# Reordering the projections with rotary embedding and the recurrent readout so that TensorE issues the next block before the current one's post-processing

### Which function is being tuned?

```python
def apply_rope(x, cos, sin):
    ...
    x1, x2 = jnp.split(x, 2, axis=-1)
    return jnp.concatenate([x1 * cs - x2 * sn, x2 * cs + x1 * sn], axis=-1)

# inside chunk_gla, for each head and direction
    o = jnp.einsum('bnlhk,nbhkv->bnlhv', qc * jnp.exp(b), s_start)
    scores = jnp.einsum('bnihk,bnjhk->bnhij', qc * jnp.exp(b - b_ref), kc * jnp.exp(b_ref - b))
    scores = jnp.where(jnp.tril(...), scores, 0.0)
    o = o + jnp.einsum('bnhij,bnjhv->bnihv', scores, vc)
```

### What was edited?

`proj_fm` issues the matmuls of block bi + 1 before the post-processing of block bi. `raw` and `t1` become two buffers each, and the swap result alternates between `ps[2]` and `ps[3]`. The readout issues the scores and the mask of tile t + 1 before the three output matmuls of tile t; its buffers (`scm`, `ps[4:6]`, `ps[6:8]`) were already double. No arithmetic is added or removed.

```diff
 def proj_fm(C, k, dst, src, nk, w, col0, R, ps, rope=None, scale=None, tmp=None):
     T = C.T
-    for bi, (t0, n) in enumerate(TOKBLOCKS):
+
+    def mm_block(bi):
+        t0, n = TOKBLOCKS[bi]
         p = ps[bi % 2]
         ...
+
+    def post_block(bi):
+        t0, n = TOKBLOCKS[bi]
+        p = ps[bi % 2]
         if rope is not None and bi > 0:
             cos, sin, Pm = rope
-            raw, t1, p2 = tmp
+            raw, t1, p2 = tmp[0][bi % 2], tmp[1][bi % 2], tmp[2][bi % 2]
             ...
+    nb = len(TOKBLOCKS)
+    mm_block(0)
+    for bi in range(nb):
+        if bi + 1 < nb:
+            mm_block(bi + 1)
+        post_block(bi)
...
-            raw = C.sb([64, 512], BF16)
-            t1 = C.sb([64, 512], F32)
+            raw = [C.sb([64, 512], BF16) for _ in range(2)]
+            t1 = [C.sb([64, 512], F32) for _ in range(2)]
...
-                for t in range(2, NT_TILES):
+                def p2_scores(t):
                     pS = ps[4 + t % 2]
                     ...
+
+                def p2_readout(t):
+                    sc = scm[t % 2]
                     po = ps[6 + t % 2]
                     ...
+                p2_scores(2)
+                for t in range(2, NT_TILES):
+                    if t + 1 < NT_TILES:
+                        p2_scores(t + 1)
+                    p2_readout(t)
```

More of the change, by code:

```diff
@@ L829, in body_attn @@
                 for u in range(4):
-                    proj_fm(C, k, qk[u], hT, 8, wda, (u // 2) * 128 + (u % 2) * 64, 64, ps[0:2], rope=(cosD, sinD, P64), tmp=(raw, t1, ps[2]))
+                    proj_fm(C, k, qk[u], hT, 8, wda, (u // 2) * 128 + (u % 2) * 64, 64, ps[0:2], rope=(cosD, sinD, P64), tmp=(raw, t1, ps[2:4]))
                 proj_tm(C, vaug, hT, 8, wda, 256, 128, ps[0:2])
@@ L888, in body_attn @@
                                  reads=[rawf[c], g, rs], writes=[dst[t0 // 128 + j] for j in range(ntile)])
-            proj_fm(C, k, kr, hT, 8, wlat, 640, 32, ps[0:2], rope=(cosR, sinR, P32), tmp=(raw, t1, ps[2]))
+            proj_fm(C, k, kr, hT, 8, wlat, 640, 32, ps[0:2], rope=(cosR, sinR, P32), tmp=(raw, t1, ps[2:4]))
             qn = C.sb([128, NTOK], BF16)
@@ L903, in body_attn @@
                 proj_fm(C, k, qn, cqn, 3, qupb, h * 96, 64, ps[0:2])
-                proj_fm(C, k, qr, cqn, 3, qupb, h * 96 + 64, 32, ps[0:2], rope=(cosR, sinR, P32), tmp=(raw, t1, ps[2]))
+                proj_fm(C, k, qr, cqn, 3, qupb, h * 96 + 64, 32, ps[0:2], rope=(cosR, sinR, P32), tmp=(raw, t1, ps[2:4]))
                 proj_fm(C, k, kn, ckvn, 2, kvupb, h * 128, 64, ps[0:2])
```

### What does the profiler show before the change?

The page is one execution under the profiler, slowest core; times in us unless marked ns, Lnnn a source line. Parts: engine busy times, 40 slices in busy tenths (PEclk is TensorE's granted clock), DMA queues, the critical chain, the costliest instruction groups (busy, mean ns, idle before and its releaser), DMA issues.

```text
span 10884.4 us, 116511 instructions; the slowest of 8 cores (10773.3 to 10884.4 us)
## 1 busy us (share of the span) xinstructions
PE 6482.4 (60%) x37777; PEld 3674.4 (34%) x37777; DVE 3343.6 (31%) x5953; ACT 2035.8 (19%) x4188; POOL 926.0 (9%) x1139
## 2 busy tenths in 40 slices
PE   6465557764287777787563334333435776666767
PEld 1233222223174444444232222222124544444432
DVE  1422342223730000001374444444455100000036
ACT  0344334431010000000003323333110000000000
POOL 0000000000002222222000000000000122222200
PEclk9788878885597777777785556655657866776667
DMA  6000000022029999999521000000300799999961
GB/s 215 23 9 9 11 11 3 4 65 80 6 51 150 151 152 152 156 157 149 119 91 26 8 12 16 12 12 12 107 24 18 108 156 159 162 157 161 160 132 62
DMA packets 1096415, 889.29 MB, mean 82 GB/s; under 512 B 117862, under 2 KB 943110, under 8 KB 1095814
## 3 DMA queue, kind: packets, MB, share of 16 engines
q0 software_dynamic: 839568, 584.70, 39.9%
q1 hardware_dynamic: 142646, 159.56, 4.7%
q10 hardware_dynamic: 113616, 137.58, 4.4%
HBM read 1343.84 MB, written 98.28 MB: 132 GB/s over the span
## 4 chain that ended last, share of the span: by engine, by line
PE 35%; DMA 30%; DVE 18%; issue 9%; ACT 6%; DVEq 1%; ACTq 0%; POOL 0%; SPq 0%; POOLq 0%
DMA t<-wu 21%; PE p L1514 7%; PE p L1024 4%; DMA t<-xe_scr 4%; PE p L718 3%; ACT t L588 3%; PE p L581 2%; PE p L1504 2%; PE p L1501 2%; PE p L593 2%; PE p L545 2%; DVE t L1264 2%; PE p L1196 2%; DVE t L636 1%; DVE t L638 1%
## 5 line engine op out<-in xcount | busy, mean ns | idle before, releaser
L1501 PE MATMUL p<-t 128*128 128x288 bf16 (+1 forms) x5632 | 1056.1, 348 | 597.8 <-DMA t<-wg 345.0
L1504 PE MATMUL p<-t 128*128 128x288 bf16 (+1 forms) x5632 | 1077.1, 353 | 524.0 <-DMA t<-wu 524.0
L1507 DVE TENSOR_TENSOR t<-t,p 128x288 bf16<-128x288 f32 (+1 forms) x704 | 308.2, 438 | 2758.0 <-PE p L1504 2758.0
L1501 PEld LDWEIGHTS p<-t 128*128 128x128 bf16 x5632 | 661.1, 120 | 914.7 <-issue 676.4
L1504 PEld LDWEIGHTS p<-t 128*128 128x128 bf16 x5632 | 667.0, 121 | 838.6 <-issue 594.9
L1514 PE MATMUL p<-t 128*128 128x512 bf16 (+1 forms) x3520 | 883.0, 420 | 0.0
L1506 ACT ACTIVATE t<-p 128x288 f32<-128x288 f32 (+1 forms) x704 | 279.9, 398 | 2878.5 <-PE p L1501 2878.5
L588 ACT ACTIVATE t<-p 128x512 bf16<-128x512 f32 (+1 forms) x1184 | 681.7, 591 | 412.2 <-PE p L581 395.5
L581 PE MATMUL p<-t 128*128 128x512 bf16 (+1 forms) x1776 | 620.5, 415 | 2.4 <-DVE t L479 2.0
L1024 PE MATMUL p<-t 128*128 128x512 bf16 x2048 | 510.6, 418 | 173.5 <-DVE t L1030 109.7
L593 PE MATMUL p<-t 128*128 128x129 bf16 (+1 forms) x4672 | 453.3, 217 | 263.7 <-ACT t L588 175.6
(11 more groups left out here) (277 smaller groups left out, 6840.7 us busy)
## 6 DMA issues: line engine op xcount, KB each, us to landing
t<-wg POOLq DMA_DIRECT2D x352, 512.0 KB, 20.1
t<-wu POOLq DMA_DIRECT2D x352, 512.0 KB, 20.2
t<-wd POOLq DMA_DIRECT2D x352, 512.0 KB, 20.3
y_scr<-t SPq DMA_DIRECT2D x64, 512.0 KB, 8.2
t<-ada_w SPq DMA_DIRECT2D x4, 6144.0 KB, 22.1
t<-ada_w ACTq DMA_DIRECT2D x4, 6144.0 KB, 22.4
xmid_scr<-t POOLq DMA_DIRECT2D x34, 512.0 KB, 5.3
t<-xmid_scr SPq DMA_DIRECT2D x34, 512.0 KB, 9.7
```

Of the source, the lines that this page charges most:

```text
L1501: T.mm(pgb, lambda e: e.matmul(pgb[:, :NS], lhsT=wgb[b][:, k_, j * 128:(j + 1) * 128], rhs=xT[:, k_, :], start=(k_ == 0), stop=(k_ == 7)), ...
L1504: T.mm(pub, lambda e: e.matmul(pub[:, :NS], lhsT=wub[b][:, k_, j * 128:(j + 1) * 128], rhs=xT[:, k_, :], start=(k_ == 0), stop=(k_ == 7)), ...
L1507: T.op("dve", lambda e: e.tensor_tensor(out=hid[fc][:], in0=sgb[:, :NS], in1=pub[:, :NS], op=ALU.mult), reads=[sgb, pub], writes=[hid[fc]])
```

### What were the times without the change?

| | before |
|---|---|
| median of 3 runs | 10877.45 us (10868.82 to 10889.45) |
| profiled execution, its own time | 10885.75 us |
| its span on the slowest core (core 7) | 10884.4 us |
| spans of the 8 cores | 10773.3 to 10884.4 us |
| TensorE busy with matmuls | 6482.4 us (60%) |
| VectorE busy | 3343.6 us (31%) |
| ScalarE busy | 2035.8 us (19%) |
| mean granted TensorE clock, core 7 | 0.724 of full speed |

### What happened to the run time?

New time over old: 0.9775, so faster.

| | before | after |
|---|---|---|
| median of 10 runs | 10872.64 us (10807.92 to 10892.27) | 10614.76 us (10575.26 to 10691.29) |
| ratio, after to before | | 0.9775, 95% interval 0.9745 to 0.9805 |
| profiled execution, span of the slowest core | 10884.4 us | 10600.5 us |

The ratio puts the gain at 245 us (0.0225 x 10872.64), between 212 and 277 us by its interval. That is more than the 197 us between the 10877.45 us that the prediction started from and its 10680 us.

The account below looks back on a forecast made before the run. Where the change acts, round trips between engines were taken to bound the kernel, not any engine's work. Projections 70 us plus readout 135 us, less 5 to 10 us for the clock, made 10680 us, range 10615 to 10750 us.

Parts of the forecast that it names:

- The readout term: Recurrent heads' readout: two tiles share one round trip, 0.65 us a tile for direction 1; 240 tiles give about 135 us.
- the discount: Readout: a little less gain for direction 0, whose output ScalarE copies; 240 tiles at 0.6 us, less a little.
- The projection term: Rotated projections: next block's matmuls fill the copy wait; 75 blocks at 0.95 us give about 70 us.
- its wait before the last swap: Rotated projections: each keeps the wait before its last swap, since nothing is issued ahead of it.
- the limit that was forecast at 2.3 us: Rotated projections: VectorE's three operations limit a block at about 2.3 us, just above TensorE's 1.91 us plus the swap.
- The loss by the clock: Stretches where the denser TensorE is granted a lower clock than before: 5 to 10 us given back.
- the strongest way to end slower: Attention and following experts: clock lower by three per cent or more, about 10920 us; chance of over 0.2% slower 0.03.

### Why was the prediction right in its mechanism and short in its size?

**The main cause.** The change removed round trips between engines (TensorE's result goes to another engine, and TensorE stands until that engine's answer is back), and no work: VectorE and ScalarE are busy as long as before, to within 4 us in each changed stretch of core 0. The largest part is the readout of the recurrent heads. There TensorE used to stand about 0.8 us in each of 256 tiles until VectorE had masked the scores. Issuing the next tile's scores first puts two tiles into one round trip: 1.29 us a tile became 1.29 us a pair. With the readout alone changed, the kernel took 10699.71 us, 0.9836 of before, and the recurrent heads fell from 1853.8 to 1693.2 us. With the projections alone changed it took 10782.86 us, 0.993 of before. The gains of the two, 178 and 76 us, sum to 254 us, that of the whole, 245 us, to well within the intervals. With one more tile of look-ahead the recurrent heads fell further, from 1691 to 1658 us in the median of the cores, and a tile from 0.65 to about 0.5 us, which shows that it was still latency, not an engine's work, that limited a pair.

**The readout term was too small.** The prediction said 0.65 us a tile for direction 1, a little less gain for direction 0, and 135 us in all. The recurrent heads lost 163 us. The 0.65 us was right (1.29 us a pair). The step that was off is the discount, which came to 135 / 240 = 0.56 us a tile: both directions gained the same, 19.3 to 20.0 us before and 9.5 to 10.2 us after for 15 tile steps, so about 0.66 us a step, or 158 us over 16 readouts. The remaining 5 us lie at the ends of the readouts and in the rest of that stretch.

**The projection term was right in its sum, in part by luck: 70 us predicted, 73 us measured.** The prediction counted 0.95 us for each of three blocks in each of 25 projections, which makes 46 us in differential and 26 us in latent attention; measured were 53 and 20 us, two misses that cancel. In differential attention a block went from 3.25 to 2.18 us, and a whole projection from 13.88 to 10.20 us, 3.7 us less and not 2.85: the step into its first rotated block shrank too. In latent attention the blocks gained as forecast (3.13 to 2.17 us), but not all of it reached the stretch. The prediction had each projection keep its wait before the last swap as it was. It is kept, but not as it was: from 1.04 us it became 0.70 us in differential attention, and from 1.16 us it became 1.80 us in the eight narrow projections of latent attention. Eight times 0.64 us is 5 us, about what is missing there. (Of the 33 waits that are left, 25 are these; the other eight stand before a third swap in latent attention.) VectorE's three operations did become the limit that was forecast at 2.3 us: in latent attention, where TensorE has 3 matmuls a block and waits, they follow each other without a wait in 2.17 us. In differential attention a block takes the same 2.18 us, and TensorE shows no wait either, so there both are at their limit or close to it.

**One cause in that term was told too simply.** The prediction put the gain of all rotated blocks down to TensorE's wait for ScalarE's copy, filled by the new order. In latent attention, with 3 matmuls a block, the copy itself was late, because it had to wait until VectorE had finished with the single `raw`: there the second temporaries alone brought the stretch from 849 us down to between 829 and 834 us, and the order alone brought nothing (850.0 us). In differential attention, with 8 matmuls a block, neither half of the change gains: the temporaries alone leave 1016 to 1020 us (before 1017), the order alone makes it 1055 us. Only both together give 965 us. Each of these two runs is one execution, read on cores that agree within 6 us. Why the order costs without the second tiles is in its timeline: the copy waits for VectorE, and the next matmuls are already spent, so TensorE's wait is collected into one of 2.72 us at the end of each projection. In that wait its granted clock falls from 1.00 to 0.50, and the 24 matmuls behind it take 6.9 us in the mean in place of 4.5 us; over the twelve places where a projection follows another, that is 29 of the 37 us lost.

**The loss by the clock did not come.** The prediction gave back 5 to 10 us for a lower granted clock in a denser TensorE, and named a larger fall of it as the strongest way to end slower. In the profiled executions the mean granted clock of the cores was 0.723 to 0.755 before and 0.740 to 0.754 after; over all cores of the 13 executions before and 12 after whose clocks are on record, it was 0.740 and 0.745 in the mean. The expert stages were 16 us shorter, not longer, in the median of the cores. That amount is within what these stages differ between the cores of one execution, and is not claimed as an effect.

**The sum.** The prediction's 70 + 135, less 5 to 10, is its 197 us. The runs show 73 + 163 = 236 us in the changed stretches, and 245 us (212 to 277) in all. The 28 us missing in the readout, 3 us in the projections and the 5 to 10 us of the give-back that did not come make up 36 to 41 us of the difference of 48 us; the rest is far inside the interval.

### What carries over to other kernels?

When an engine runs in program order and a tile's chain goes from it to another engine and back, one tile of look-ahead halves the time per tile if two tiles' own work fits into the round trip; count the round trip in the timeline, divide by the tiles in flight, and compare with each engine's own work. Look-ahead in the order and a second copy of each temporary belong together: in differential attention neither half alone brought a gain, and the order alone collected the waits into one long one and lost 37 us, while in latent attention the second temporaries alone brought nearly all of it. Ask of each stage which wait its block ends on. When part of a sum is discounted on a guess ("a little less"), read the rows of that variant too; here they showed the same time.

### What did the runs show of the hardware?

- With the new order and single temporaries TensorE stood 2.72 us at the end of a projection and was busy for 0.88 us of the 4.4 us around this wait. The granted clock fell within the wait, and was 0.60 over the 7.2 us behind it, although TensorE was then fully busy. So it went at all 96 such places of the 8 cores (in five the clock fell up to 1.6 us after the wait). With waits of 1.04 us in the kernel before, it stayed at 1.00 at the same places. The differential-attention heads took 37 us more than before, and the slower matmuls account for about 29 us of it. That the wait itself is what lowers the clock was not isolated by a run of its own. The page "TensorE: Matmul & The Clock Gate" of the Trainium skill, section "HAM oscillation — how this bites in real kernels", says that an idle stretch between bursts of matmuls lets the next burst start at the lower clock; by that rule, the trace agrees in direction.
- After the change VectorE started an independent operation, the first of the next block, 0.61 us after the one before it (398.28 to 398.89), although each of them took 0.68 us, while one that reads the result of the one before started 0.79 us after it (397.49 to 398.28). So a block takes VectorE 0.78 + 0.79 + 0.61 = 2.18 us, a little less than the 2.25 us from the start of its first operation to the end of its third in the kernel before.
